# Start addresses of TensorE's moving operands in a fp32r encoder step

## The chip, the cores and the metric

One program on one core of a Trainium2 chip. The metric is the device time of one execution in microseconds (us), as the median of several runs; lower is better.

## What is computed

The reference is one layer of a hybrid streaming encoder, in float32, on 512 prompt frames and 32 sample frames (544 columns in all, called `ROWS`, kept as features by frames):

```python
mem_k, mem_v = split(rmsnorm(mem_prompt) @ w_mem_kv)          # 256 memory tokens
z = rmsnorm(x) @ w_in                                         # 2048 -> 4608
q_a, k_a, v_a, q_m, x_b, g_b = split(z)
o_a = band_attention(q_a, k_a, v_a)                           # 8 heads x 128
o_m = softmax_attend(q_m, mem_k, mem_v)                       # 4 heads x 128
o_b = rg_lru(causal_conv4(x_b)) * gelu(g_b)                   # 512 wide
x1 = x + concat(o_a, o_m, o_b) @ w_out                        # 2048 -> 2048
val, gate = split(causal_dwconv3(rmsnorm(x1) @ w_up))         # 2048 -> 2 x 6144
y = x1 + (gelu(gate) * val) @ w_down                          # 6144 -> 2048
```

It returns y, the new keys and values, and the last columns of the two convolutions (`f_conv` is that of the wide one: 96 tiles of 128 features, 4 numbers each).

## The kernel before

**High and low parts.** Float32 precision is had from fp32r matmuls: each operand is split into a high part (cast to fp32r) and a low part (what is left), and one product is three matmuls that add into the same PSUM bank: high weights by high columns, high weights by low columns, low weights by high columns. The weights are the stationary operand (128 x 128), the activations the moving one, always 272 columns (`HALF`) of 4 bytes, so one matmul reads 1,088 bytes in each partition. Every matmul has a weight load of its own.

**Stage one, about 60 to 780 us** (units of `w_in`, the attention, then `w_out`). The activations lie in `xh` and `xl`, `[P, 16, 544]` each. A unit makes one tile of 128 output features: for each of 16 steps k it issues six matmuls over both halves of the columns (c0, c1): L2321 high by high and L2322 high weights by low columns for c0, the same for c1, then L2324 low weights by high columns for c0 and c1. The last two units of `w_out` are the lines 2637 and 2645. Altogether 1,600 matmuls of each of the three kinds, and 192 in the last two units. Between them stand the attention's matmuls.

**Stage two, about 783 to 2,307 us** (up- and down-projection). It is a Strassen-like scheme with seven products of half-size blocks for each *cell* (`CELLS` = 80: 48 of the up-projection, then 32 of the down-projection, in four chunks of 8). `multiply(p, i)` issues product p of cell i: 8 steps in the up-projection (24 matmuls, lines 2688, 2689, 2690), 6 in the down-projection (18 matmuls):

```python
mm(out, w_high, high[:, k, :], ...)      # L2688
mm(out, w_high, low[:, k, :], ...)       # L2689
ins = mm(out, w_low, high[:, k, :], ...) # L2690
```

TensorE's order is written out by hand; within a cell it is products 5, 6, then 1 of the next cell, 7, 2 of the next, 4, 3. The weights come from a ring of three (`ring_h`, `ring_l`), which ScalarE (L1403) and VectorE (L1995) fill from the loaded pairs, one product ahead or more.

**Forms.** A *form* is the moving operand of one product, `[P, 8, 272]` in the up-projection. They are made once, from x1, and read 48 times. Products 1, 2, 3 read three blocks of x1 (`bh[0..2]`, `bl[0..2]`, tile `b_forms`); products 5, 6, 7, 4 read sums of blocks, `t1`, `t2`, `t3`, `t4`, which lie over `xh` and `xl`. In the trace their tiles are named t0 to t7: t0/t1 are the high and low part of `t3`, t2/t3 of `t2`, t4/t5 of `t1`, t6/t7 of `t4` (the trace leaves the number out). The down-projection's forms `[P, 6, 272]` are made per chunk, seven for each, and lie in ten *slots* `fh[n]`, `fl[n]`, used in turn.

**Addresses**, worked out from the allocations. 1,088 = 4 x 256 + 64, so from step to step a form's start moves by 64 modulo 256. A form is 8,704 = 34 x 256 bytes, a slot 13,056 = 51 x 256 bytes, of which the low part begins 6,528 = 25.5 x 256 behind the high part. `xh` is at 51,328 (128 mod 256), the tile's other end `xl` at the same residue; the ring of weights at 137,344 and 153,728 (both 128 mod 256); the region `overlay` at 177,120 (224 mod 256). Hence, before:

| moving operand | starts, mod 64 | low part against high part, mod 256 |
|---|---|---|
| `xh`, `xl` | 0 | same |
| the four t forms | 0 | same |
| the three b forms | 32 | same |
| slots 0, 1, 7, 8 (in `overlay`) | 32 | 128 apart |
| slots 2 to 6 (over `xh`, `xl`), 9 | 0 | 128 apart |

The other pieces that the change touches are `f_last` (the wide convolution's last columns, written by ScalarE, stored by one DMA on SP's queue at L892), `eps` and `zero` (constants of one column), and the waits of SP for the small outputs at the end.

Of the kernel before, what the change touches and what calls it, by code (L numbers as in the profile page):

```python
# [22 lines left out]
ALU = mybir.AluOpType  # L23
ACT = mybir.ActivationFunctionType
F32 = mybir.dt.float32
# [44 lines left out]
WARM = 11  # L70

# [57 lines left out]
def encoder(nc, xT, memT, cache_kT, cache_v, cache_mkT, cache_mv, params, rel_table, w_in,  # L129
            w_mem_kv, w_rg_a, w_rg_i, w_out, w_up, w_down,  # L130
            yT, kT_out, vT_out, mkT_out, mvT_out, b_conv_out, b_h_out, f_conv_out):
    with ExitStack() as ctx:
# [12 lines left out]
        def here():  # L145
            return -(-nc.sbuf_base // 32) * 32
# [3 lines left out]
        x_at = here()  # L150
        xh = sb("xh", [P, KT, ROWS], F32R)
        xl = sb("xl", [P, KT, ROWS], F32R)
# [8 lines left out]
        eps = sb("eps", [P, 1])  # L161
        zero = sb("zero", [P, 1])
# [56 lines left out]
        def over(name, shape, offset, dt=F32):  # L219
# [21 lines left out]
        assert overlay + 6 * form <= nc.sbuf_top, nc.sbuf_top - overlay  # L241
# [4 lines left out]
        s1_first = over("s1_first", [P, K8 * P], overlay + 5 * form)  # L246
        sum1 = over("sum1", [P, ROWS], overlay + 5 * form + 4 * K8 * P)
        sq1 = over("sq1", [P, ROWS], overlay + 5 * form + 4 * K8 * P + 4 * ROWS)
        t3h, t3l, t2h, t2l, t1h, t1l, t4h, t4l = (
            over(f"t{n}", [P, K8, HALF], x_at + n * form, F32R) for n in range(8))  # L250
# [11 lines left out]
        assert u_at + 24 * HALF + 4 * (3 * up_w + 2 * cv_w) <= rows_at + KT * ROWS * 4  # L262
# [9 lines left out]
        slot_at = [overlay, overlay + slot_size, x_at + 3 * slot_size, x_at + 2 * slot_size, x_at,  # L272
                   x_at + slot_size, x_at + 4 * slot_size, overlay + 2 * slot_size,
                   overlay + 3 * slot_size, u_at]
# [5 lines left out]
                 over("stage1", [P, 2, ROWS], x_at + 5 * slot_size)]  # L280
        y_rest = over("y_rest", [P, 2, ROWS], u_at + slot_size)
        assert u_at + slot_size + 8 * ROWS <= rows_at + KT * ROWS * 4 and 5 * slot_size + 8 * ROWS <= 8 * form
# [289 lines left out]
        def _(sp):  # L572
# [266 lines left out]
            for g in range(CELLS - 1):  # L839
# [72 lines left out]
            sp.wait_ge(small_out, 16 * 3)  # L912
# [136 lines left out]
        def _(act):  # L1049
# [312 lines left out]
            def hi_x1(k):  # L1362

                f, n = form_of(k)
                act.wait_ge(tile_read, U_OUT + k + 1)
                if f:
                    nc.scalar.mul(bh[:, 2, n, :], rows[:, k, HALF:ROWS], col("g_ffn", k)).then_inc(b22_hi, 1)
# [4 lines left out]
                nc.scalar.mul(bh[:, f, n, :], rows[:, k, 0:HALF], col("g_ffn", k)).then_inc(x1_hi, 1)  # L1372
# [82 lines left out]
            def tap_f(i, gate):  # L1455
# [11 lines left out]
                nc.scalar.copy(f_last[:, tile, :].rearrange("p (c n) -> p c n", c=2), lasts  # L1467
# [34 lines left out]
            nc.scalar.mul(bh[:, 1, n, :], rows[:, last, 0:HALF], col("g_ffn", last)).then_inc(x1_hi, 1)  # L1502
# [3 lines left out]
            nc.scalar.mul(bh[:, 2, n, :], rows[:, last, HALF:ROWS], col("g_ffn", last)).then_inc(b22_hi, 1)  # L1506
# [78 lines left out]
        def _(dve):  # L1585
# [392 lines left out]
            def lo_x1(k):  # L1978
# [3 lines left out]
                v.scalar_tensor_tensor(bl[:, f, n, :], rows[:, k, 0:HALF], col("g_ffn", k),  # L1982
                                       bh[:, f, n, :].bitcast(F32), ALU.mult, ALU.subtract
# [210 lines left out]
            v.tensor_tensor(bl[:, 2], rows[:, K8:KT, HALF:ROWS], bh[:, 2].bitcast(F32), ALU.subtract  # L2194
# [119 lines left out]
        def _(pe):  # L2314
# [340 lines left out]
            def multiply(p, i):  # L2655
# [22 lines left out]
                if i < FT:  # L2678
                    high, low = {1: (bh[:, 0], bl[:, 0]), 2: (bh[:, 1], bl[:, 1]), 3: (bh[:, 2], bl[:, 2]),
# [104 lines left out]
```

## Time and profile before

| | us |
|---|---|
| median of 3 runs (lowest, highest) | 2312.46 (2312.43, 2312.79) |
| span of the profiled execution | 2310.7 |
| TensorE busy, matmuls | 2303.2, 18,000 records |
| TensorE busy, weight loads | 2284.7 |
| VectorE, ScalarE, GpSimd busy | 1780.9, 1156.9, 307.2 |

The profile gives no time of its own for the execution besides its span; the span is 1.8 us under the median of the runs. Matmuls overlap: one takes about 288 ns from its start to its end, but the next starts some 125 ns after it, and this distance from start to start (the *spacing*) is what counts. It is read from the timeline, whose starts have a step of 0.01 us, over a product of 24 or 18 matmuls.

### The profile page before, as it was taken

The numbers are of one execution on the slowest core, as the hardware profiler recorded it, in microseconds if no ns is written. First come the engines' busy times: TensorE is split into PE (matmuls) and PEld (weight loads), VectorE is DVE, ScalarE is ACT, GpSimd is POOL, SyncE is SP. The second block draws the span as 40 slices with busy tenths as digits, with TensorE's granted clock in tenths as the row PEclk, the third lists the DMA queues.
The fourth block names the chain that finished last, engine by engine and source line by source line (L and its number), as shares of the span: only waits on it lengthen the run. The fifth ranks groups of instructions, "written<-read, shape, count | busy, mean of one in ns | idle before, by whom it ended". The sixth has DMA issues, their size and how long they took to land.

```text
span 2310.7 us, 44975 instructions
## 1 busy us (share of the span) xinstructions
PE 2303.2 (100%) x18000; PEld 2284.7 (99%) x18000; DVE 1780.9 (77%) x2410; ACT 1156.9 (50%) x1885; POOL 307.2 (13%) x258
## 2 busy tenths in 40 slices
PE   9999999999999999999999999999999999999999
PEld 8999999999999999999999999999999999999999
DVE  6788667665424888888888888888888988786876
ACT  4566454454322555555555455545555555454543
POOL 5100000000112111111121121111211110000000
PEclk9999999999999999999999999999999999999999
DMA  9522333332533434434343344343434678687864
GB/s 295 150 83 78 110 90 89 106 89 83 176 102 115 113 111 133 120 116 137 112 141 117 118 126 127 111 140 111 139 116 146 174 198 208 157 206 161 214 146 102
DMA packets 479142, 309.87 MB, mean 134 GB/s; under 512 B 10841, under 2 KB 457177, under 8 KB 478953
## 3 DMA queue, kind: packets, MB, share of 16 engines
q1 hardware_dynamic: 470520, 289.97, 42.6%
q0 software_dynamic: 8432, 17.27, 4.6%
q8 instruction: 132, 2.16, 0.4%
q14 instruction: 58, 0.47, 0.1%
HBM read 255.79 MB, written 53.51 MB: 134 GB/s over the span
## 4 chain that ended last, share of the span: by engine, by line
PE 63%; DVE 3%; issue 1%; ACT 0%; DMA 0%; DVEq 0%; ACTq 0%
PE out L2688 21%; PE out L2690 21%; PE out L2689 21%; DVE ring_l L1995 1%; DVE fl L2229 0%; DVE t L1988 0%; ACT ring_h L1403 0%; DVE pair L2022 0%; DVE s_buf L2005 0%; DVE out L2093 0%; DVE pair L2029 0%; DMA out_yT<-rows 0%; ACT t L1382 0%; DVE rows L2159 0%; DVE rows L2176 0%
## 5 line engine op out<-in xcount | busy, mean ns | idle before, releaser
L1995 DVE TENSOR_TENSOR ring_l<-pair,ring_h 128x1024 fp32r<-128x1024 f32 (+1 forms) x384 | 455.7, 1187 | 178.2 <-ACT ring_h L1403 178.1
L1403 ACT CAST ring_h<-pair 128x1024 fp32r<-128x1024 f32 (+1 forms) x384 | 383.0, 998 | 321.9 <-DVE pair L2022 228.0
L2688 PE MATMUL out<-t,ring_h 128*128 128x272 f32 x1536 | 443.8, 289 | 1.1 <-DVE ring_l L1995 0.6
L2690 PE MATMUL out<-t,ring_l 128*128 128x272 f32 x1536 | 444.1, 289 | 0.0
L2321 PE MATMUL out<-xh,wh 128*128 128x272 f32 x1600 | 442.7, 294 | 0.0
L2689 PE MATMUL out<-t,ring_h 128*128 128x272 f32 x1536 | 441.9, 288 | 0.0
L2322 PE MATMUL out<-xl,wh 128*128 128x272 f32 x1600 | 431.5, 288 | 0.0
L2688 PE MATMUL out<-fh,ring_h 128*128 128x272 f32 x1344 | 387.6, 288 | 2.3 <-DVE ring_l L1995 1.6
L2690 PE MATMUL out<-fh,ring_l 128*128 128x272 f32 x1344 | 387.5, 288 | 0.0
L2689 PE MATMUL out<-fl,ring_h 128*128 128x272 f32 x1344 | 386.3, 287 | 0.0
L2324 PE MATMUL out<-xh,wl 128*128 128x272 f32 x1600 | 331.8, 289 | 0.0
L2688 PE MATMUL out<-b_forms,ring_h 128*128 128x272 f32 x1152 | 331.7, 288 | 0.0
L2689 PE MATMUL out<-b_forms,ring_h 128*128 128x272 f32 x1152 | 330.6, 287 | 0.0
L2690 PE MATMUL out<-b_forms,ring_l 128*128 128x272 f32 x1152 | 330.0, 286 | 0.0
L2321 PEld LDWEIGHTS out<-xh,wh 128*128 128x128 f32 x1600 | 301.6, 188 | 2.1
L2322 PEld LDWEIGHTS out<-xl,wh 128*128 128x128 f32 x1600 | 301.0, 188 | 0.7
L2688 PEld LDWEIGHTS out<-t,ring_h 128*128 128x128 f32 x1536 | 289.2, 188 | 2.1 <-issue 1.7
L2689 PEld LDWEIGHTS out<-t,ring_h 128*128 128x128 f32 x1536 | 289.1, 188 | 0.0
L2690 PEld LDWEIGHTS out<-t,ring_l 128*128 128x128 f32 x1536 | 288.6, 188 | 0.0
L2688 PEld LDWEIGHTS out<-fh,ring_h 128*128 128x128 f32 x1344 | 253.4, 189 | 4.0 <-DVE fl L2229 2.0
L2689 PEld LDWEIGHTS out<-fl,ring_h 128*128 128x128 f32 x1344 | 252.9, 188 | 0.0
L2690 PEld LDWEIGHTS out<-fh,ring_l 128*128 128x128 f32 x1344 | 252.6, 188 | 0.0
(287 smaller groups left out, 3960.2 us busy)
## 6 DMA issues: line engine op xcount, KB each, us to landing
pair<-in_w_up SPq DMA_DIRECT2D x192, 512.0 KB, 3.9
raw<-in_w_in SPq DMA_DIRECT2D x36, 1024.0 KB, 5.5
pair<-in_w_down SPq DMA_DIRECT2D x64, 384.0 KB, 4.5
pair_d<-in_w_down SPq DMA_DIRECT2D x64, 384.0 KB, 4.5
h_forms<-fb SPq DMA_DIRECT2D x24, 816.0 KB, 6.0
fr<-h_forms SPq DMA_DIRECT2D x24, 816.0 KB, 6.7
out_yT<-stage POOLq DMA_DIRECT2D x31, 544.0 KB, 7.8
raw<-in_w_out SPq DMA_DIRECT2D x16, 1024.0 KB, 5.9
```

Source lines behind the costliest of these rows:

```text
L1403: nc.scalar.copy(ring_h[:, n % 3, 0:width(i)], weight_of(p, i)).then_inc(op_hi, 1)
L1995: v.tensor_tensor(ring_l[:, n % 3, 0:w], weight_of(p, i), ring_h[:, n % 3, 0:w].bitcast(F32), ALU.subtract).then_inc(op_lo, 1)
L2321: mm(dst, w_high, hs, start=first, stop=False)
L2322: mm(dst, w_high, ls, start=False, stop=False)
L2324: ins = mm(dst, w_low, hs, start=False, stop=last)
L2688: mm(out, w_high, high[:, k, :], start=opens and k == 0, stop=False, skip_group_check=True)
L2689: mm(out, w_high, low[:, k, :], start=False, stop=False, skip_group_check=True)
L2690: ins = mm(out, w_low, high[:, k, :], start=False, stop=k == tiles - 1, skip_group_check=True)
```

## The change

It moves buffers; no computation is changed, and the instructions on each engine stand in the same order but for one more DMA and one instruction's operands here and there.

- `xh` begins at a multiple of 256, and `xl` 128 beyond the residue of `xh`. A room of 320 bytes is left behind them.
- Each of the six b forms and eight t forms has an offset of its own, `B_FIRST` and `T_FIRST`.
- `overlay` begins at a multiple of 256; slots get 128 or 256 bytes of offset.
- To find the bytes, `eps` and `zero` become one tile, and `f_last` is cut in two at tile 52 and laid into unused ends of other buffers, so its store is two DMAs.
- As a result the buffers behind move too: the ring of weights goes from 128 to 64 mod 256.

The starts after it, worked out in the same way (step 0; each step adds 64):

| moving operand | high part, mod 256 | low part, mod 256 | starts, mod 64 (high, low) |
|---|---|---|---|
| `xh`, `xl` | 0 | 128 | 0, 0 |
| t3 form (t0/t1), product 7 | 0 | 32 | 0, 32 |
| t2 form (t2/t3), product 6 | 48 | 112 | 48, 48 |
| t1 form (t4/t5), product 5 | 112 | 112 | 48, 48 |
| t4 form (t6/t7), product 4 | 128 | 64 | 0, 0 |
| b forms of product 1 | 16 | 80 | 16, 16 |
| b forms of product 2 | 80 | 112 | 16, 48 |
| b forms of product 3 | 112 | 16 | 48, 16 |
| all ten slots | 0 or 128 | 128 apart | 0, 0 |

```diff
+F_SPLIT = 52
+B_FIRST = (16, 80, 80, 112, 112, 272)
+T_FIRST = (0, 32, 48, 112, 112, 112, 128, 320)
+X_ROOM = 320
...
-        x_at = here()
-        xh = sb("xh", [P, KT, ROWS], F32R)
-        xl = sb("xl", [P, KT, ROWS], F32R)
+        x_at = -(-here() // 256) * 256
+        xh = nc.alloc_sbuf_tensor_at("xh", [P, KT, ROWS], F32R, offset=x_at)
+        xl = nc.alloc_sbuf_tensor_at("xl", [P, KT, ROWS], F32R, offset=x_at + 4 * KT * ROWS + 128)
+        sb("x_room", [P, (x_at - here() + 8 * KT * ROWS + X_ROOM) // 4])
...
-        f_last = sb("f_last", [P, 2 * FT, 4])
-        overlay = nc.sbuf_base
+        overlay = -(-nc.sbuf_base // 256) * 256
...
-        b_forms = over("b_forms", [P, 3, 2, K8, HALF], overlay, F32R)
-        bh, bl = b_forms[:, :, 0], b_forms[:, :, 1]
+        def form_at(name, first):
+
+            lead = first % 32 // 4
+            t = over(name, [P, lead + K8 * HALF], first - 4 * lead, F32R)
+            return t[:, lead:].rearrange("p (k n) -> p k n", k=K8)
+        b_forms = [form_at(f"b{n}", overlay + n * form + B_FIRST[n]) for n in range(6)]
+        bh, bl = b_forms[0::2], b_forms[1::2]
...
         t3h, t3l, t2h, t2l, t1h, t1l, t4h, t4l = (
-            over(f"t{n}", [P, K8, HALF], x_at + n * form, F32R) for n in range(8))
+            form_at(f"t{n}", x_at + n * form + T_FIRST[n]) for n in range(8))
...
-        slot_at = [overlay, overlay + slot_size, x_at + 3 * slot_size, x_at + 2 * slot_size, x_at,
-                   x_at + slot_size, x_at + 4 * slot_size, overlay + 2 * slot_size,
-                   overlay + 3 * slot_size, u_at]
+        slot_at = [overlay, overlay + slot_size + 128, x_at + 3 * slot_size + 128, x_at + 2 * slot_size + 128,
+                   x_at, x_at + slot_size, x_at + 4 * slot_size + 256, overlay + 2 * slot_size + 256,
+                   overlay + 3 * slot_size + 256, u_at]
...
-                    sp.dma_start(f_conv_out, f_last[:]).then_inc(small_out, 16)
+                    sp.dma_start(f_conv_out[:, 0:F_SPLIT, :], f_last[0][:]).then_inc(small_out, 16)
+                    sp.dma_start(f_conv_out[:, F_SPLIT:, :], f_last[1][:]).then_inc(small_out, 16)
...
-            sp.wait_ge(small_out, 16 * 3)
+            sp.wait_ge(small_out, 16 * 4)
```

The only instruction that is added stands on SP's queue, in the down-projection's second chunk, between loads of `w_down`. Before (`pair` and `pair_d` are the weights' landing buffers, `fr` a reloaded form):

```order
285 L828 DMA fr_139<-h_forms 128x6x272
286 L793 DMA pair_d<-in_w_down 128x6x128 x2
287 L793 DMA pair_106<-in_w_down 128x6x128 x4
288 L892 DMA out_f_conv<-f_last 128x384
289 L793 DMA pair_d<-in_w_down 128x6x128 x4
```

and with the change:

```order
285 L845 DMA fr_148<-h_forms 128x6x272
286 L810 DMA pair_d<-in_w_down 128x6x128 x2
287 L810 DMA pair_113<-in_w_down 128x6x128 x4
288 L909 DMA out_f_conv<-f_last_123 128x208
289 L910 DMA out_f_conv<-f_last_124 128x176
290 L810 DMA pair_d<-in_w_down 128x6x128 x4
```

One store has become two smaller ones, ahead of the same loads.

## Rows read from the trace of the kernel before

**Rows 1.** The profile's page: span, busy times, granted TensorE clock in 40 slices (tenths)
```profile
span 2310.7 us, 44975 instructions
PE 2303.2 (100%) x18000; PEld 2284.7 (99%) x18000; DVE 1780.9 (77%) x2410; ACT 1156.9 (50%) x1885; POOL 307.2 (13%) x258
...
PEclk9999999999999999999999999999999999999999
```

**Rows 2.** The page's chain that ended last, as shares of the span
```profile
PE 63%; DVE 3%; issue 1%; ACT 0%; DMA 0%; DVEq 0%; ACTq 0%
```

**Rows 3.** Windows by stage: busy us (xinstructions) of each engine, clock, DMA share, GB/s
```profile
60.00:320.00 260.00, 260.00 (x1974) 254.16 (x1973) 195.58 (x365) 146.95 (x266) 8.50 (x8) 1.00 0.36 102
...
780.00:1800.00 1020.00, 1018.59 (x8111) 1017.32 (x8110) 885.41 (x1113) 535.96 (x875) 182.41 (x142) 1.00 0.42 127
1800.00:2311.00 511.00, 505.95 (x4024) 504.26 (x4022) 406.04 (x493) 256.95 (x378) 44.94 (x38) 1.00 0.69 171
```

**Rows 4.** Waits of TensorE, longest in total first: us, times, longest us
```profile
PE out L2688 <- DVE ring_l L1995: 2.3, 6, 1.3
```

**Rows 5.** TensorE's costliest groups: busy us, mean ns of one (matmuls overlap), idle time before
```profile
L2690 PE MATMUL out<-t,ring_l 128*128 128x272 f32 x1536 | 444.1, 289 | 0.0
...
L2321 PE MATMUL out<-xh,wh 128*128 128x272 f32 x1600 | 442.7, 294 | 0.0
...
L2688 PE MATMUL out<-fh,ring_h 128*128 128x272 f32 x1344 | 387.6, 288 | 2.3 <-DVE ring_l L1995 1.6 <-DVE stage L2058 0.3 <-DVE fl L2229 0.3
...
L2688 PE MATMUL out<-b_forms,ring_h 128*128 128x272 f32 x1152 | 331.7, 288 | 0.0
```

**Rows 6.** Timeline of TensorE, one cell of the up-projection, products' first matmuls: start us, duration us
```profile
1340.24 0.29 PE L2688 MATMUL out<-t,ring_h 128*128 128x272 f32 x1
...
1343.26 0.29 PE L2688 MATMUL out<-t,ring_h 128*128 128x272 f32 x1
...
1346.29 0.29 PE L2688 MATMUL out<-b_forms,ring_h 128*128 128x272 f32 x1
...
1349.28 0.29 PE L2688 MATMUL out<-t,ring_h 128*128 128x272 f32 x1
...
1352.30 0.29 PE L2688 MATMUL out<-b_forms,ring_h 128*128 128x272 f32 x1
...
1355.30 0.29 PE L2688 MATMUL out<-t,ring_h 128*128 128x272 f32 x1
...
1361.31 0.29 PE L2688 MATMUL out<-t,ring_h 128*128 128x272 f32 x1
```

**Rows 7.** Timeline of TensorE, down-projection, first matmuls of slots 2, 3, 0, 4, 1, 5
```profile
1886.06 0.29 PE L2688 MATMUL out<-fh,ring_h 128*128 128x272 f32 x1
...
1888.32 0.29 PE L2688 MATMUL out<-fh,ring_h 128*128 128x272 f32 x1
...
1890.55 0.29 PE L2688 MATMUL out<-fh,ring_h 128*128 128x272 f32 x1
...
1892.83 0.29 PE L2688 MATMUL out<-fh,ring_h 128*128 128x272 f32 x1
...
1895.09 0.29 PE L2688 MATMUL out<-fh,ring_h 128*128 128x272 f32 x1
...
1897.34 0.29 PE L2688 MATMUL out<-fh,ring_h 128*128 128x272 f32 x1
```

**Rows 8.** Timeline of TensorE, a unit of w_out, first matmuls three steps apart
```profile
702.25 0.29 PE L2321 MATMUL out<-xh,wh 128*128 128x272 f32 x1
...
704.52 0.29 PE L2321 MATMUL out<-xh,wh 128*128 128x272 f32 x1
```

**Rows 9.** Timeline of TensorE: first of three 512-column matmuls, and the next after them
```profile
265.35 0.39 PE L2481 MATMUL out<-prob_high,v_high 128*128 128x512 f32 x1
...
266.05 0.33 PE L2481 MATMUL out<-prob_high,v_high 128*128 128x384 f32 x1
```

More of the change, by code:

```diff
@@ L261, in encoder @@
         ub = over("ub", [P, 3 * up_w + 2 * cv_w], u_at + 24 * HALF)
-        assert u_at + 24 * HALF + 4 * (3 * up_w + 2 * cv_w) <= rows_at + KT * ROWS * 4
+        f_last = [over("f_last0", [P, F_SPLIT, 4], wl_at + 12 * K8 * P + 12 * HALF),
+                  over("f_last1", [P, 2 * FT - F_SPLIT, 4], u_at + 24 * HALF + 4 * (3 * up_w + 2 * cv_w))]
+        assert 12 * K8 * P + 12 * HALF + 16 * F_SPLIT <= 8 * 16 * P
+        assert u_at + 24 * HALF + 4 * (3 * up_w + 2 * cv_w) + 16 * (2 * FT - F_SPLIT) <= rows_at + KT * ROWS * 4
         val_at, gate_at = (0, up_w), 2 * up_w
@@ L279, in encoder @@
         stage = [over("stage0", [P, 2, ROWS], rows_at + 16 * K6 * P),
-                 over("stage1", [P, 2, ROWS], x_at + 5 * slot_size)]
+                 over("stage1", [P, 2, ROWS], x_at + 5 * slot_size + 256)]
         y_rest = over("y_rest", [P, 2, ROWS], u_at + slot_size)
-        assert u_at + slot_size + 8 * ROWS <= rows_at + KT * ROWS * 4 and 5 * slot_size + 8 * ROWS <= 8 * form
+        assert u_at + slot_size + 8 * ROWS <= rows_at + KT * ROWS * 4 and 5 * slot_size + 256 + 8 * ROWS <= 8 * form + X_ROOM
         xc, ga, gi, dec, tan = (rows[:, n, :] for n in range(5))
@@ L1366, in hi_x1 @@
                 if f:
-                    nc.scalar.mul(bh[:, 2, n, :], rows[:, k, HALF:ROWS], col("g_ffn", k)).then_inc(b22_hi, 1)
+                    nc.scalar.mul(bh[2][:, n, :], rows[:, k, HALF:ROWS], col("g_ffn", k)).then_inc(b22_hi, 1)
                 if k == 0:
@@ L1371, in hi_x1 @@
                     act.wait_ge(small_out, 16 * 2)
-                nc.scalar.mul(bh[:, f, n, :], rows[:, k, 0:HALF], col("g_ffn", k)).then_inc(x1_hi, 1)
+                nc.scalar.mul(bh[f][:, n, :], rows[:, k, 0:HALF], col("g_ffn", k)).then_inc(x1_hi, 1)
             def scale_x1(k):
@@ L1466, in tap_f @@
                 lasts = ub[:, n:n + 2 * (DEC + CF - 1)].rearrange("p (c n) -> p c n", c=2)[:, :, 0:CF - 1]
-                nc.scalar.copy(f_last[:, tile, :].rearrange("p (c n) -> p c n", c=2), lasts
+                nc.scalar.copy(f_last[tile >= F_SPLIT][:, tile % F_SPLIT, :].rearrange("p (c n) -> p c n", c=2), lasts
                                ).then_inc(f_kept, 1)
@@ L1501, in _ @@
             act.wait_ge(tile_read, U_OUT + last + 1)
-            nc.scalar.mul(bh[:, 1, n, :], rows[:, last, 0:HALF], col("g_ffn", last)).then_inc(x1_hi, 1)
+            nc.scalar.mul(bh[1][:, n, :], rows[:, last, 0:HALF], col("g_ffn", last)).then_inc(x1_hi, 1)
             act.wait_ge(tile_ready, U_END)
@@ L1505, in _ @@
             hi_t(t2h[:, 0:T4_FIRST, :], rows[:, 0:T4_FIRST, 0:HALF])
-            nc.scalar.mul(bh[:, 2, n, :], rows[:, last, HALF:ROWS], col("g_ffn", last)).then_inc(b22_hi, 1)
+            nc.scalar.mul(bh[2][:, n, :], rows[:, last, HALF:ROWS], col("g_ffn", last)).then_inc(b22_hi, 1)
             act.wait_ge(sums_x1, last)
@@ L2193, in _ @@
             dve.wait_ge(means_ready, N_X1ROWS + 1)
-            v.tensor_tensor(bl[:, 2], rows[:, K8:KT, HALF:ROWS], bh[:, 2].bitcast(F32), ALU.subtract
+            v.tensor_tensor(bl[2][:], rows[:, K8:KT, HALF:ROWS], bh[2][:].bitcast(F32), ALU.subtract
                             ).then_inc(b22_lo, 1)
@@ L2678, in multiply @@
                 if i < FT:
-                    high, low = {1: (bh[:, 0], bl[:, 0]), 2: (bh[:, 1], bl[:, 1]), 3: (bh[:, 2], bl[:, 2]),
+                    high, low = {1: (bh[0], bl[0]), 2: (bh[1], bl[1]), 3: (bh[2], bl[2]),
                                  5: (t1h, t1l), 6: (t2h, t2l), 7: (t3h, t3l), 4: (t4h, t4l)}[p]
```

18 lines of the change are left out of this document (10 added, 8 removed).

## The prediction

> **What bounds the kernel now.** I read the page first: the matmuls are busy for 2303.2 of 2310.7 us, and the granted clock is at its full level, 2.4 GHz, in all 40 slices [rows 1]. The chain that ended last is TensorE for 63% of the span by the profile's count and VectorE for 3% [rows 2]. The windows by stage say the same more sharply: over the stretches of the projections the matmuls cover all but 1.4 and 5.1 us, while VectorE, the next engine, has 885.4 of 1020 and 406.0 of 511 us [rows 3]. The longest wait of TensorE in total is 2.3 us in six pieces, for VectorE's low parts [rows 4]. So nobody feeds TensorE too late; the time is the number of its matmuls by their spacing. Nearly all are of one kind: fp32r, 272 columns, 4,992 over `xh` and `xl`, 4,608 over the t forms, 3,456 over the b forms and 4,032 over the slots, 17,088 together, from the counts of the groups [rows 5] by three. At 2310.7 us one nanosecond of spacing is worth 17.1 us, 0.74%.
>
> 272 columns at 2.4 GHz are 113.3 ns. The spacing is longer, and it isn't the same everywhere. In a cell of the up-projection the seven products of 24 matmuls stand 3.02 (t1), 3.03 (t2), 2.99 (b), 3.02 (t3) and 3.00 us (b) apart, then two in 6.01 [rows 6]: 125.8, 126.3, 124.8, 125.8 and 125.0 ns for a matmul, each row good to about 0.3 ns. I take 126.0 for t1 and t2, 125.8 for t3 and t4, 124.9 for the b forms. In the down-projection the products of 18 take 2.26 (slot 2), 2.23 (slot 3), 2.28 (slot 0), 2.26 (slot 4) and 2.25 us (slot 1) [rows 7], that is 125.6, 123.9, 126.7, 125.6 and 125.0 ns. In a unit of `w_out` 18 matmuls take 2.27 us, 126.1 ns [rows 8]. The same shape, the same engine clock, no wait, and yet 123.9 to 126.7 ns: what differs between these groups is where the operand begins. The excess grows with the columns: three matmuls of 512 take 0.70 us, 233 ns each against 213.3 [rows 9], so it is the reading of the moving operand that runs some 9% below one column a cycle, with a part that the start decides.
>
> The Trainium skill ("TensorE: Matmul & The Clock Gate", Back-to-back issue gap) gives N / 2.4 plus about 2.5 ns as the gap between warm matmuls, 115.8 ns for 272 columns, whatever their address. This trace does not agree for fp32r: no product above comes under 123.9, and equal column counts differ by 2.8.
>
> **The change part by part.** The additions first. One more DMA on SP's queue, two `memset` operands in one tile, `f_last` in two tiles: TensorE waits for none of these, the store of `f_last` lands in the middle of the down-projection, and SP's loads behind it have the ring's lead; both bounds are 0, up to one longest wait of 1.3 us [rows 4]. I take 0. ScalarE and VectorE write a form once and TensorE reads it 48 times, so a slower write at an odd address has no price that shows; the cover is VectorE's 13% of free time in the up-projection [rows 3], and a TensorE faster by 1 or 2% does not use it up.
>
> What remains is the spacing. No row shows a start at an odd multiple of 16, nor the ring of weights at 64 instead of 128 mod 256, so every term is bounded by the fastest and slowest product that the trace has, 123.9 and 126.7 ns [rows 7], and the values are chosen by the nearest row.
>
> - `xh`, `xl`: low part moved 128 away from the high part, starts still on 64. The rows with just this are slots 2, 3 and 4, 125.6, 123.9 and 125.6, on average 125.0 ns, against 126.1 now. 4,992 matmuls by -1.1 ns: **-5.5 us** (bounds -11.0 and +3.0).
> - t2 and t1: from starts on 64 to odd multiples of 16. The nearest row off the 64 grid with high and low near together is that of the b forms, 124.9, against 126.0 (the mean of 3.02 and 3.03 us). 2,304 by -1.1: **-2.5 us** (-4.8, +1.6).
> - t3 and t4: still on multiples of 32, low part moved by 32 and by 192. Half of the way from 125.8 to 124.9, 2,304 by -0.45: **-1.0 us** (-4.4, +2.1).
> - b forms: from odd multiples of 32 to odd multiples of 16. They are already off the grid of 64; between their own row, 124.9, and the fastest, 123.9, I take a fifth: 3,456 by -0.2: **-0.7 us** (-3.5, +6.2).
> - Slots 0, 1, 7, 8: they go from odd multiples of 32 to multiples of 64, from 2.28 and 2.25 us, mean 2.265, to the mean of slots 2, 3 and 4, 2.25. These four serve 11 of the 28 forms, each for 8 cells: 88 products by -0.015: **-1.3 us**. The other slots keep their residues but follow other neighbours, and slots 2 and 4 against 3 (2.26, 2.23) show that alike slots can differ: for all 224 products by -0.02 or +0.025 the bounds are -4.5 and +5.6.
> - Attention, norms and memory part, about 900 records, mostly other shapes: the operands keep to 32 or better, 0.
>
> The sum is -5.5 - 2.5 - 1.0 - 0.7 - 1.3 = **-11.0 us**: 2310.7 becomes 2299.7 for the profiled execution, and with the 1.8 us by which the median of the runs stands above that span, **2301.5**. All bounds at once would be -28 and +19, 2284 and 2331.
>
> **The rivals.** *The reading is freed further.* An odd multiple of 16 would set the moving operand's reads out of step with those of the weights, and part of the 9% goes. For: an excess of some 12 ns is there to be had (126 less 113.3), and within the slots 128 bytes of difference already give the fastest product. Against: no product in the trace is under 123.9. If the 5,760 matmuls that get such starts (b, t1, t2) fell from 125.3 to 123.0, they would give -13 in place of the -3.2 above: 2291.
>
> *Nothing but a shuffle.* The excess may be a cost of the column count, and the differences those of the rhythm in which one product leaves the next. For: slots 2 and 3 have the same residues (128 and 0) and take 2.26 and 2.23 us [rows 7]; this no rule on starts explains. Then gains in one form come back in the next, and the time stays within 2312 +/- 4. The Trainium skill ("Advanced Engine Details and Errata", SBUF Cachelines) has lines of 16 bytes in SBUF with full speed for further hits in the same line. All starts before and after are multiples of 16, so by that rule each matmul touches the same 68 lines and the change does nothing, 2312.5; that the trace has b and t forms 1 ns apart although both begin on such a line speaks against it.
>
> *Slower: the weights' side.* Every matmul reads a weight tile while it streams, and the ring moves by 64 bytes against all forms. The order of good and bad residues may be one of differences between the two addresses; a residue that is good now may then meet a bad partner. For: slot 0, whose high part stands at 224 mod 256 before the weights' 128, is slowest at 126.7. Against: all four residues of 64 are run through in four steps in any form, so a shift by 64 merely begins elsewhere. Its price, if all forms off the slots end at the slowest row: x +3.0, t +3.7, b +6.2, in all +13; at half of that, 2319. It decides as soon as the mean spacing rises by 0.27 ns. The Trainium skill ("TensorE: Matmul & The Clock Gate", Step-by-step: what each phase is for) says that moving operand and weight load have separate read ports into SBUF, so that the one takes nothing from the other; by it this rival can't be. No row here shows a matmul without its weight load, so the trace does not decide it.
>
> **How the numbers follow.** A measurement of this kernel tells 0.2%, 4.6 us, from no change. The forecast's own case, 2296 to 2307, has 0.45; the freed reading, around 2291, 0.2; the shuffle, 2308 to 2316, 0.18; slower, around 2319, 0.17. So faster 0.65, the same 0.18, slower 0.17. The predicted time is that of the likeliest, 2301.5. The range leaves out the last twentieth of the freed reading, which would need all forms at the fastest row, and most of the slower case: 2286 to 2315.
>
> **What would show it.** In the changed profile the matmuls must still fill the span, at the full clock and with waits of a few us. Right would be: 18 matmuls of `w_out` in 2.25 us and not 2.27; the products of t1 and t2 at 3.00 where they stood at 3.02 and 3.03; slots 0 and 1 no slower than their neighbours; b near 2.99. If b, t1 and t2 fall below 2.95, the freed reading is right and the terms for odd multiples of 16 were too small. If `w_out` stays at 2.27, the 128 bytes between the parts do nothing outside the slots. If a product's time goes down and its successor's up by as much, it is the shuffle. Wrong in kind would be a new wait: L2688 waiting longer for `ring_l`, or SP late with a load behind its second store.

## The result and the profile after

The changed kernel takes 2307.47 us against 2312.55 for the kernel before in the same comparison, a ratio of 0.9977 with a 95% interval of 0.9969 to 0.9985. That is 5.1 us, 0.2%, faster, where 11.0 us were forecast. One of the eleven executions of the changed kernel took 4,561.92 us, for no reason that is known; the median is 2307.36 without it, and the ratio goes by the others alone. The profiled execution has a span of 2305.0 us, 5.7 less than before.

The page looks as before in everything but TensorE's busy time, 2296.9 for 2303.2 us [rows 1]; the other engines' times are the same to 0.6 us:

```profile
span 2305.0 us, 44976 instructions
...
PE 2296.9 (100%) x18000; PEld 2278.5 (99%) x18000; DVE 1780.4 (77%) x2410; ACT 1157.4 (50%) x1885; POOL 307.6 (13%) x258
...
PEclk9999999999999999999999999999999999999999
```

The longest wait of TensorE is the one of before, 2.3 us in six pieces [rows 4]; here the line has another number:

```profile
PE out L2706 <- DVE ring_l L2013: 2.3, 6, 1.3
```

So nothing new is waited for, and the time went where it was looked for, into the spacing. The timeline tells in which stage. The first matmul of stage two starts at 783.86 us before (first fence) and at 780.27 after (second; columns: start us, duration us, engine, line, names, shapes):

```profile
783.86 0.29 PE L2688 MATMUL out<-b_forms,ring_h 128*128 128x272 f32 x1
```

```profile
780.27 0.29 PE L2706 MATMUL out<-b,ring_h 128*128 128x272 f32 x1
```

Stage one gave 3.6 us in this pair of profiles. (The mark itself is good to 1.5 us only: in seven runs below with the same stage one it stands between 780.86 and 781.77 us. The spacing is the surer measure: 4.3 ns less for a step of six matmuls, averaged over the 587 steps that follow one another without anything between, which would be 3.4 us in 800 steps.) From the first to the last matmul of the up-projection it is 1018.28 us for 1019.26, and in the down-projection 517.96 for 519.03: 1.0 and 1.1 us. In stage one three steps of six matmuls (L2339 to L2342) take 2.26 us where they took 2.27 [rows 8]; over twelve steps it is 9.02 against 9.08:

```profile
694.51 0.28 PE L2339 MATMUL out<-xh,wh 128*128 128x272 f32 x1
...
696.77 0.29 PE L2339 MATMUL out<-xh,wh 128*128 128x272 f32 x1
```

A cell of the up-projection, first matmuls of the products 5 (t1), 6 (t2), 1 (b), 7 (t3), 2 (b), 4 (t4), 3 (b) and of the next 5, to be held against [rows 6]:

```profile
1357.16 0.28 PE L2706 MATMUL out<-t,ring_h 128*128 128x272 f32 x1
...
1360.15 0.29 PE L2706 MATMUL out<-t,ring_h 128*128 128x272 f32 x1
...
1363.17 0.29 PE L2706 MATMUL out<-b,ring_h 128*128 128x272 f32 x1
...
1366.19 0.29 PE L2706 MATMUL out<-t,ring_h 128*128 128x272 f32 x1
...
1369.18 0.29 PE L2706 MATMUL out<-b,ring_h 128*128 128x272 f32 x1
...
1372.18 0.29 PE L2706 MATMUL out<-t,ring_h 128*128 128x272 f32 x1
...
1375.18 0.29 PE L2706 MATMUL out<-b,ring_h 128*128 128x272 f32 x1
...
1378.20 0.28 PE L2706 MATMUL out<-t,ring_h 128*128 128x272 f32 x1
```

The distances are 2.99, 3.02, 3.02, 2.99, 3.00, 3.00 and 3.02 us. The t forms stood at 3.02, 3.03, 3.02 and 3.02, so each of them has gained; the three b forms were at 3.00 and now take 3.02, 3.00 and 3.02. In nanoseconds, from the trace's starts, a cell takes 21,047 in place of 21,067: the four t products gave 71, the three b products took 51 back.

In the down-projection (slots 2, 3, 0, 4, 1, 5, as in [rows 7]) slot 0 is down from 2.28, and two values are left, 2.26 for slots that begin at 128 and 2.24 for those at 0 mod 256 (slot 0 is 2.245, as its successor begins elsewhere):

```profile
1881.61 0.29 PE L2706 MATMUL out<-fh,ring_h 128*128 128x272 f32 x1
...
1883.87 0.29 PE L2706 MATMUL out<-fh,ring_h 128*128 128x272 f32 x1
...
1886.13 0.29 PE L2706 MATMUL out<-fh,ring_h 128*128 128x272 f32 x1
...
1888.38 0.29 PE L2706 MATMUL out<-fh,ring_h 128*128 128x272 f32 x1
...
1890.62 0.29 PE L2706 MATMUL out<-fh,ring_h 128*128 128x272 f32 x1
...
1892.88 0.29 PE L2706 MATMUL out<-fh,ring_h 128*128 128x272 f32 x1
```

The extra store on SP's queue is issued at 1941.6 us, 0.6 us behind the first, and nobody waits for it.

### The profile page after: what moved, and what is told of

The parts are those of the page before. It is cut to its first block, busy times and chain, and to the rows that moved or that the text cites. A ratio compares the mean times of both kernels' runs of the same rounds, so it can differ in the third digit from the quotient of the medians.

```text
span 2305.0 us, 44976 instructions
## 1 busy us (share of the span) xinstructions
PE 2296.9 (100%) x18000; PEld 2278.5 (99%) x18000; DVE 1780.4 (77%) x2410; ACT 1157.4 (50%) x1885; POOL 307.6 (13%) x258
## 4 chain that ended last, share of the span: by engine, by line
PE 95%; DVE 3%; issue 1%; ACT 0%; DMA 0%; SPq 0%; DVEq 0%; ACTq 0%
PE out L2706 21%; PE out L2707 21%; PE out L2708 21%; PE out L2339 9%; PE out L2342 9%; PE out L2340 9%; PE out L2350 2%; PE out L2452 1%; DVE ring_l L2013 1%; DVE fl L2247 0%; PE out L2545 0%; PE out L2434 0%; ACT ring_h L1421 0%; DMA pair<-in_w_up 0%; DVE t L2006 0%
## 5 line engine op out<-in xcount | busy, mean ns | idle before, releaser
L2339 PE MATMUL out<-xh,wh 128*128 128x272 f32 x1600 | 439.4, 294 | 0.0
L2706 PE MATMUL out<-b,ring_h 128*128 128x272 f32 x1152 | 332.2, 288 | 0.0
L2707 PE MATMUL out<-b,ring_h 128*128 128x272 f32 x1152 | 331.9, 288 | 0.0
L2708 PE MATMUL out<-b,ring_l 128*128 128x272 f32 x1152 | 331.1, 287 | 0.0
L2342 PE MATMUL out<-xh,wl 128*128 128x272 f32 x1600 | 330.6, 288 | 0.0
L2339 PEld LDWEIGHTS out<-xh,wh 128*128 128x128 f32 x1600 | 301.0, 188 | 2.1
```

Source lines behind the costliest of these rows:

```text
L2339: mm(dst, w_high, hs, start=first, stop=False)
L2342: ins = mm(dst, w_low, hs, start=False, stop=last)
L2706: mm(out, w_high, high[:, k, :], start=opens and k == 0, stop=False, skip_group_check=True)
L2707: mm(out, w_high, low[:, k, :], start=False, stop=False, skip_group_check=True)
L2708: ins = mm(out, w_low, high[:, k, :], start=False, stop=k == tiles - 1, skip_group_check=True)
```

## The experiments

"Ring" is the ring of weights. All times of single products are distances of starts in the trace; a product's most frequent value is meant, and it repeats to 1 ns in nearly all of its 48 or so occurrences. A sum of such values can miss the time of a whole cell, start to start, by 2 ns. A "cell" is the seven products of the up-projection.

Theory A (*partners*): only the distance between a moving operand and the weights it meets counts. Theory B (*own starts*): the operand's own residue counts and the ring doesn't. Theory C (*rhythm*): a product's time also depends on how the one before leaves TensorE's reading. All runs but 8 and 12 are single executions. They are compared by the spacing, since ends of stages move by 1 us and more from run to run.

**1. The ring alone back at 128 mod 256.**

```diff
-X_ROOM = 320
+X_ROOM = 384
```

> The changed kernel with the room behind xh and xl 64 bytes larger: the ring of weights lies at 128 mod 256, as before the change, and every moving operand stays where the change put it. In the changed kernel the products of 24 matmuls take 3.02, 3.00, 3.02 us (b forms of products 1, 2, 3), 3.00, 3.01, 2.99, 3.00 us (t3, t2, t1, t4), the slots 2.24 (starts at 0 mod 256) or 2.26 us (at 128). If the distance from a moving operand to the weights decides (partners), these numbers all move by 0.01 to 0.03 us a product, the slots at 128 become the faster ones, and the time moves by up to 5 us either way. If the moving operand's own start decides, nothing moves by more than 0.003 us a product and the span stays at 2305.

Span 2307.0. The b products took 3.016, 3.006, 3.004, the t products (t3, t2, t1, t4) 2.992, 3.012, 2.998, 3.005: a cell of 21.033 us, 14 ns less than in the changed kernel, 0.7 us over 48 cells. The third of the b products, first matmul to the next product's, takes 3.00 us where the changed kernel has 3.02:

```profile
1356.26 0.29 PE L2706 MATMUL out<-b,ring_h 128*128 128x272 f32 x1
...
1359.26 0.29 PE L2706 MATMUL out<-t,ring_h 128*128 128x272 f32 x1
```

A step of stage one takes 0.7530 us for 0.7513 (1.4 us over 800 steps; the mark of stage two stands 2.4 us later, at 782.71). In the last eight cells of the down-projection slots that begin at 128 have become the faster ones, 2.243 us against 2.247 and 2.257. Own starts falls: none of the moving operands had moved.

**2. Everything 64 bytes higher.**

```diff
-        x_at = -(-here() // 256) * 256
+        x_at = -(-here() // 256) * 256 + 64
...
-        overlay = -(-nc.sbuf_base // 256) * 256
+        overlay = -(-(nc.sbuf_base - 64) // 256) * 256 + 64
```

> The changed kernel with xh, xl, the t forms, the b forms, the overlay and the ring of weights all 64 bytes higher: every distance between them as in the changed kernel, every residue mod 256 another. Partners: products as in the changed kernel within 0.003 us, span 2305. Own starts: the products' times change, by up to 0.03 us each. A slot outside this shift (slot 9, beside the rows) would change alone under partners.

All seven products are within 1 ns of the changed kernel's, every residue being another. The product that run 1 had brought to 3.00 us:

```profile
1354.77 0.29 PE L2706 MATMUL out<-b,ring_h 128*128 128x272 f32 x1
...
1357.79 0.28 PE L2706 MATMUL out<-t,ring_h 128*128 128x272 f32 x1
```

Slot 9, the one operand that did not move along, changed from 2.260 to 2.278 or 2.234 us. Slot 0 did move along, and yet took 2.269 in place of 2.240 us where it is read right behind slot 9. **10. Everything 32 bytes higher** (the same edit with 32):

> The changed kernel with xh, xl, the forms, the slots of both regions and the ring all 32 bytes higher. Shifted by 64 the products' times stayed the same to 1 ns. If only distances count, they do so again: 3.020, 2.999, 3.022, 2.996, 3.014, 2.993, 3.002 us, slots 2.240 and 2.260, span 2305. If the grid of 64 bytes in SBUF counts beside the distance, the products move by 0.005 to 0.03 us each.

Again the same seven products (3.020, 2.999, 3.022, 2.996, 3.014, 2.993, 3.002 us); only the slots, of which slot 9 stayed, vary (2.240 to 2.269). In the last eight cells, which do not use slot 9, the slots take 2.260 and 2.240 us in the changed kernel and in both shifted ones. With the first run this is the answer on partners: distances from the weights count, addresses do not.

**3. The b forms back at 224, high and low alike.**

```diff
-B_FIRST = (16, 80, 80, 112, 112, 272)
+B_FIRST = (224, 224, 224, 224, 224, 224)
```

> The changed kernel with all six b forms starting at 224 mod 256, high and low alike, as before the change; ring at 64. If the odd multiples of 16 made the b forms slow (3.02, 3.00, 3.02 us where they had 3.00 each), they go back to 2.997 and the span falls by 48 x 0.05 = 2.3 us to 2302.7. If it is the ring at 64 that made them slow, they stay at 3.00 to 3.02 and the span at 2305.

Span 2306.0, neither of the two. The b products took 3.006, 3.006, 2.997, together 32 ns less; but the t products, untouched, took 39 ns more (3.010, 3.014, 3.011, 3.009). A cell was 21.053 us. So the odd multiples of 16 under the b forms cost the b products 32 ns and gave their successors 39. This is the rhythm.

**4. Stage one's 128 bytes and the t forms' offsets undone.**

```diff
-T_FIRST = (0, 32, 48, 112, 112, 112, 128, 320)
+T_FIRST = (0, 0, 0, 0, 0, 0, 128, 128)
...
-        xl = nc.alloc_sbuf_tensor_at("xl", [P, KT, ROWS], F32R, offset=x_at + 4 * KT * ROWS + 128)
+        xl = nc.alloc_sbuf_tensor_at("xl", [P, KT, ROWS], F32R, offset=x_at + 4 * KT * ROWS)
```

> The changed kernel without the 128 bytes between xh and xl and with the t forms at 0 (t4 at 128), high and low alike. If the 128 bytes gave stage one its 3.6 us, a step of w_out goes back from 0.752 to about 0.757 us; if it was the ring's move, it stays at 0.752. For the t forms likewise: back to 3.02 and 3.03 us each (+0.08 us a cell, +4 us) if their own starts did it, or still near 3.00 if the ring did. Both undone: span about 2313.

Span 2310.4, where about 2313 were expected. The t products went to 3.025, 3.027, 3.028 and 3.029; the cell to 21.127 us, 80 ns up, though the b products won 23. A step of stage one took 0.7522 us. It had 0.7556 before the change and 0.7513 after it, so most of stage one's gain is there without the 128 bytes.

**9. The buffers' new places without the forms' offsets** (experiments 3 and 4 together). It is not the ring's move alone: the region of `xh`, `xl` and the t forms stands 128 lower mod 256 than before the change, and the ring 64 lower. What counts by runs 1, 2 and 10 is the distance above the weights, mod 256. It was 0 for `xh`, `xl` and the t forms and 96 for the b forms; here it is 192 for `xh`, `xl`, t1, t2 and t3, 64 for t4 and 160 for the b forms.

```diff
-B_FIRST = (16, 80, 80, 112, 112, 272)
-T_FIRST = (0, 32, 48, 112, 112, 112, 128, 320)
+B_FIRST = (224, 224, 224, 224, 224, 224)
+T_FIRST = (0, 0, 0, 0, 0, 0, 128, 128)
...
-        xl = nc.alloc_sbuf_tensor_at("xl", [P, KT, ROWS], F32R, offset=x_at + 4 * KT * ROWS + 128)
+        xl = nc.alloc_sbuf_tensor_at("xl", [P, KT, ROWS], F32R, offset=x_at + 4 * KT * ROWS)
```

> The changed kernel with b forms at 224, t forms at 0 (t4 at 128) and xl at the residue of xh, high and low alike everywhere, as before the change; what is left of the change is the ring 64 lower mod 256 and the slots. Before, a cell took 21.069 us and a step of stage one 0.7556. With the t forms so and the b forms as changed a cell took 21.127 us. If the ring's move is harmless for the forms, the cell comes back to 21.07; if it costs, 21.09 to 21.15, so that the new offsets won more than they seem (they first had to make good the ring). Stage one stays at 0.752 a step, slots at 2.24 and 2.26. Span about 2310 to 2313.

Span 2311.2. First matmul of a cell and of the next, in the timeline:

```profile
1361.56 0.29 PE L2706 MATMUL out<-t,ring_h 128*128 128x272 f32 x1
...
1382.71 0.29 PE L2706 MATMUL out<-t,ring_h 128*128 128x272 f32 x1
```

21.15 us, at the upper end of what was expected. That is 86 ns a cell more than before the change, 4.1 us in 48, while a step of stage one takes 0.7522 us: 3.4 ns less than before, 2.7 us over its 800 steps. The chain for a cell is now complete:

| from | to | ns a cell | us in 48 |
|---|---|---|---|
| before, 21,067 | ring and regions moved (run 9), 21,153 | +86 | +4.1 |
| run 9 | t forms' offsets (run 3), 21,053 | -100 | -4.8 |
| run 3 | b forms' offsets (changed), 21,047 | -6 | -0.3 |

The parts do not simply add up: without the t forms' offsets those of the b forms give 26 ns (run 9 to run 4) and not 6, and with all offsets in place 64 bytes of the ring are worth 14 ns (run 1).

**5. A series of addresses by itself.** Behind the last product, into an unused bank, over a buffer of its own:

```diff
+            pe.wait_ge(op_lo, OPS + 5)
+            LOW = 9216
...
+            def one(w, low, m, n, cols):
+                ring = ring_l if low else ring_h
+                mm(slots[3][0:cols, 0, 0:n], ring[:, 0, w // 4:w // 4 + cols], probe[:, m // 4:m // 4 + n],
+                   start=True, stop=True, skip_group_check=True)
+            for d in list(range(0, 256, 16)) + [4, 8, 24]:
+                for k in range(24):
+                    one(k % 8 * 512, 0, d, 272, P)
...
```

> The changed kernel, and behind its last product some 7,700 further fp32r matmuls into an unused PSUM bank, over a buffer that nobody else touches, with chosen addresses (they add about 0.9 ms and leave the results alone). Series: one fixed start (all 16 multiples of 16 below 256, and 4, 8, 24) against weights at 64 mod 256; the same weight tile 24 times; 128 to 512 columns; weight tiles of 32 and 64 columns in place of 128; the products' pattern (high, low, high, next step 1088 further) for starts 0, 16, 32, 48 mod 64 and the low part 0 to 240 further; the pattern of stage one. Partners (moving reads collide with weight reads): the spacing repeats with the distance of the two addresses, has a spread of some ns over the 16 starts, and falls to about 115 ns with weight tiles of 32 columns, which need a quarter of the reads. If the 9% over 113.3 ns belongs to the moving operand alone, it stays at 123 to 127 ns with narrow weights. In the products' pattern I expect low parts 128 apart at starts on 64 near 124.3 ns (2240 / 18), high and low alike there near 126, and the three b patterns of the changed kernel near 125.8 (3020 / 24), 125.0 and 125.9.

There were 6,360 such matmuls. Each series settles after some ten of them into a figure that repeats after a few, with a mean of 123.3 to 127.3 ns by its start. The first series begins after a pause of 6 us, and its matmuls stand 226.7 ns apart while the clock is at the lower level (columns of this row: window, its length, TensorE, weight loads, VectorE, ScalarE, GpSimd, clock, DMA share, GB/s):

```profile
2310.00:2313.50 3.50, 3.48 (x15) 3.48 (x16) 0.00 (x0) 0.00 (x0) 0.00 (x0) 0.50 0.00 0
```

That is 272 columns at 1.2 GHz and nothing over: the excess belongs to the full clock. Three series of 272 columns, the last 14 matmuls of each; the time from the first start to the last is the duration less the 0.29 us of the last one, over 13:

```profile
2319.02 1.94 PE L2739 MATMUL out<-probe,ring_h 128*128 128x272 f32 x14
```

```profile
2346.15 1.89 PE L2739 MATMUL out<-probe,ring_h 128*128 128x272 f32 x14
```

```profile
2428.09 1.89 PE L2739 MATMUL out<-probe,ring_h 128*32 128x272 f32 x14
```

The first starts at 32 mod 256 and takes 126.9 ns, the second at 176, 123.1. The third is the first again with a weight tile of 32 columns in place of 128: 123.1. (Each is good to 1 ns; the trace's starts give 126.7, 123.3 and 123.3.) At a start of 64 it was 126.7 against 124.5. So narrower weight tiles save 2 to 3 ns. That this is their reads is likely, not shown, as such a matmul also writes 32 partitions of PSUM and not 128. The expected 115 ns did not come: some 10 ns of the excess over 113.3 stay with a quarter of the weight reads. In the products' pattern the 64 pairs of offsets ran from 123.9 (start 16, low part 224 further) to 126.8 ns, stage one's pattern from 123.9 (16 and 96; 48 and 0) to 126.8; the changed kernel's stage one, 0 and 128, is at 125.3. The changed kernel's three b patterns were at 124.7, 124.5 and 125.0, in place 125.8, 125.0 and 125.9: the table of single pairs doesn't give the time in company.

**6 to 8. Offsets after that table.** Run 6 has the first line of this alone. Run 7 moves the t forms too and sets ring and regions 128 higher mod 256, so that of the other distances only slot 9's changes. Run 8 has stage one's offsets as well (the lines of `xh` and `xl`):

```diff
-B_FIRST = (16, 80, 80, 112, 112, 272)
-T_FIRST = (0, 32, 48, 112, 112, 112, 128, 320)
-X_ROOM = 320
+B_FIRST = (16, 240, 272, 496, 528, 752)
+T_FIRST = (0, 32, 64, 112, 112, 112, 144, 368)
+X_ROOM = 576
...
-        x_at = -(-here() // 256) * 256
+        x_at = -(-(here() - 128) // 256) * 256 + 128
-        xh = nc.alloc_sbuf_tensor_at("xh", [P, KT, ROWS], F32R, offset=x_at)
-        xl = nc.alloc_sbuf_tensor_at("xl", [P, KT, ROWS], F32R, offset=x_at + 4 * KT * ROWS + 128)
+        xh = nc.alloc_sbuf_tensor_at("xh", [P, 4 + KT * ROWS], F32R, offset=x_at)
+        xh = xh[:, 4:].rearrange("p (k n) -> p k n", k=KT)
+        xl = nc.alloc_sbuf_tensor_at("xl", [P, 4 + KT * ROWS], F32R, offset=x_at + 4 * KT * ROWS + 96)
+        xl = xl[:, 4:].rearrange("p (k n) -> p k n", k=KT)
...
-        overlay = -(-nc.sbuf_base // 256) * 256
+        overlay = -(-(nc.sbuf_base - 128) // 256) * 256 + 128
```

> The changed kernel with the b forms alone moved: high parts at 16 mod 256, low parts at 240. In the long series of the earlier run this pair (start 16, low part 224 further) was the fastest of 64, 123.9 ns a matmul, where the pairs of the changed kernel had 124.7 to 125.6. If a product's time is that of its own pair, the three b products go from 3.020, 2.999, 3.022 to 2.975 us each and the span falls by 48 x 0.116 = 5.6 us to 2299.5. If what the neighbours do matters as much (the rhythm in which a product is entered), the b products get 2.98 to 3.01, the t products move by up to 0.02 us although nothing of theirs changed, and the gain is 1 to 4 us.

> As the run with the b forms at 16 and 240, and the t forms after the table of the long series too: t3 at 0 and 32, t2 at 64 and 112, t1 at 112 and 112, t4 at 144 and 112 (16 and 224 further, as the b forms). Own pairs: 2.99, 2.99, 3.01, 2.975 us for t3, t2, t1, t4; together with b a cell of 20.89 us in place of 21.05, span 2297. Neighbours: 2300 to 2305.

> As the last, and xh at 16 mod 64 with xl 96 further, the fastest pair of the series in stage one's pattern (123.9 ns against 125.3 for the changed kernel's 0 and 128). A step of w_out goes from 0.7513 to 0.7435 us if own pairs decide and the time falls by another 6 us (2292 to 2294 for the median); if the fillers between the steps reset the rhythm, by 2 to 3 us. Against the kernel before the ratio is 0.991 to 0.992, or 0.995 with neighbours.

Run 6: span 2305.0, a gain in the cell of 7 ns, 0.3 us in all, less than either case had expected. The b products took 2.986, 2.993 and 3.000, but t4, which had not been touched, went from 3.002 to 3.033 and t1 from 2.993 to 3.016. The timeline of its cell shows the 3.03 between the sixth row and the seventh:

```profile
1357.69 0.29 PE L2706 MATMUL out<-t,ring_h 128*128 128x272 f32 x1
...
1360.71 0.29 PE L2706 MATMUL out<-t,ring_h 128*128 128x272 f32 x1
...
1363.72 0.29 PE L2706 MATMUL out<-b,ring_h 128*128 128x272 f32 x1
...
1366.71 0.29 PE L2706 MATMUL out<-t,ring_h 128*128 128x272 f32 x1
...
1369.71 0.29 PE L2706 MATMUL out<-b,ring_h 128*128 128x272 f32 x1
...
1372.70 0.31 PE L2706 MATMUL out<-t,ring_h 128*128 128x272 f32 x1
...
1375.73 0.29 PE L2706 MATMUL out<-b,ring_h 128*128 128x272 f32 x1
...
1378.73 0.29 PE L2706 MATMUL out<-t,ring_h 128*128 128x272 f32 x1
```

Run 7: cell 20.973, span 2302.2. Run 8: 2300.16 us, ratio to the kernel before 0.9947 (0.9933 to 0.9960), 4.0 us less than run 7. A step of stage one takes 0.7468 us on average, for 0.7513. In the last units of `w_out` steps of 0.748 and 0.738 us take turns; where the attention's matmuls stand between, most stay at 0.75. Stage two begins at 777.11 us.

**11. Whole cells by themselves.** 32 sets of offsets, each for two cells in the kernel's order, and some series of column counts, behind the last product as in run 5.

> The changed kernel and behind its last product about 12,000 further matmuls over a buffer of their own (some 1.5 ms more): 240 to 304 columns at four starts; stage one's pattern with the 544 columns cut as 272 + 272 and as 256 + 288; then 32 whole cells of seven products in the kernel's order, each twice, with 32 sets of offsets, the first that of the last kernel (cell measured 20.974 us in place), the second that of the changed kernel (21.047 us). If the time of a cell follows from the seven pairs, the order of products and the ring alone, these two come out at 20.97 and 21.05 us here too, although nothing else runs; if VectorE's, ScalarE's or DMA's traffic has a part in it, they come out faster. The other 30 are chosen from the table of single pairs, which would put them all near 20.92 us; with neighbours they spread from 20.85 to 21.1. On columns: if the reading goes in frames, 256 columns take 113 to 120 ns as before and 272 take 123 to 127, a step of more than 16 / 272; 256 + 288 would then cost less than 272 + 272 (250 ns) only if 288 stays under 130.

Here VectorE, ScalarE and the DMA engines are still, as the window over the series shows (busy us of TensorE, weight loads, VectorE, ScalarE and GpSimd, clock, DMA share, GB/s):

```profile
2320.00:3700.00 1380.00, 1380.00 (x11035) 1380.00 (x11034) 0.00 (x0) 0.00 (x0) 0.00 (x0) 1.00 0.00 1
```

The second cell of the first two sets, first matmul and first matmul behind it:

```profile
2441.07 0.29 PE L2773 MATMUL out<-probe,ring_h 128*128 128x272 f32 x1
...
2462.04 0.29 PE L2773 MATMUL out<-probe,ring_h 128*128 128x272 f32 x1
...
2483.11 0.28 PE L2773 MATMUL out<-probe,ring_h 128*128 128x272 f32 x1
...
2504.15 0.29 PE L2773 MATMUL out<-probe,ring_h 128*128 128x272 f32 x1
```

20.973 and 21.047 us, to the nanosecond what the same offsets took in the running kernels. So the traffic of the other engines has no part in it. What ran before has: the first cell of a pair, behind another set's, differs from the second by up to 30 ns. The other 30 sets spread from 20.914 to 21.073 us around a mean of 20.999, where the table of pairs had them all alike. The changed kernel's own set was one of the slowest. As for columns, 14 matmuls each of 256 and 288 at a start of 0:

```profile
2323.99 1.81 PE L2773 MATMUL out<-probe,ring_h 128*128 128x256 f32 x14
...
2371.47 2.03 PE L2773 MATMUL out<-probe,ring_h 128*128 128x288 f32 x14
```

117.7 and 133.1 ns. The same 24 matmuls of 256 columns, with the same addresses, had settled at 113.3 ns in run 5, behind matmuls of 192 columns in place of 240 (its last 14):

```profile
2392.95 1.75 PE L2739 MATMUL out<-probe,ring_h 128*128 128x256 f32 x14
```

And 272 columns at a start of 64 kept 126.7 ns in run 5 and 125.2 here. So addresses alone do not fix the time of a short series: more than one figure can repeat, and what ran before is the likely chooser. (The two runs were on different chips, but the kernel's own seven products take the same to 1 ns in both.) Six matmuls of stage one's pattern took 750.0 ns cut as 272 + 272 and 740.1 ns as 256 + 288. This was not tried in the kernel.

**12. The fastest of these cells in the kernel,** as an edit of run 8:

```diff
-B_FIRST = (16, 240, 272, 496, 528, 752)
-T_FIRST = (0, 32, 64, 112, 112, 112, 144, 368)
+B_FIRST = (0, 304, 464, 496, 576, 624)
+T_FIRST = (0, 32, 32, 64, 80, 80, 272, 416)
```

> The version with xh at 16 mod 64 and xl 96 further (2300.2 us, cell 20.974 us), with the offsets of the fastest of the 30 further cells that were measured by themselves: b forms at 0, 304, 464, 496, 576, 624 and t forms at 0, 32, 32, 64, 80, 80, 272, 416. By itself this cell took 20.914 us. If a cell measured by itself holds in place, the products take 2.996, 2.986, 2.986, 2.979, 2.984, 2.986, 2.997 us in the order 5, 6, 1, 7, 2, 4, 3, and the time falls by 48 x 0.060 = 2.9 us to 2297.3. If something beside the addresses has a part, it stays at 2300 or goes up.

2297.96 us, ratio to the kernel before 0.9938 (0.9925 to 0.9952), the fastest version here; against run 8, 2.2 us in the medians and 2.3 in the spans (2296.0 for 2298.3), where 2.9 were expected; from the first matmul of the up-projection to the last it is 2.6. The cell in place:

```profile
1351.20 0.29 PE L2708 MATMUL out<-t,ring_h 128*128 128x272 f32 x1
...
1354.19 0.29 PE L2708 MATMUL out<-t,ring_h 128*128 128x272 f32 x1
...
1357.18 0.29 PE L2708 MATMUL out<-b,ring_h 128*128 128x272 f32 x1
...
1360.16 0.29 PE L2708 MATMUL out<-t,ring_h 128*128 128x272 f32 x1
...
1363.14 0.29 PE L2708 MATMUL out<-b,ring_h 128*128 128x272 f32 x1
...
1366.13 0.29 PE L2708 MATMUL out<-t,ring_h 128*128 128x272 f32 x1
...
1369.11 0.28 PE L2708 MATMUL out<-b,ring_h 128*128 128x272 f32 x1
...
1372.11 0.29 PE L2708 MATMUL out<-t,ring_h 128*128 128x272 f32 x1
```

20.91 us, as measured alone: 2.99, 2.99, 2.98, 2.98, 2.99, 2.98 and 3.00.

## Why the prediction was right and wrong

**What bounds the kernel** was read rightly: span, waits and clock stayed, and every microsecond came out of the spacing. That the additions cost nothing held too.

**Direction right, size off by more than a half.** The terms against what they measured, in us of the profiled execution:

| term | forecast | measured |
|---|---|---|
| stage one | -5.5 | -3.6 (-3.4 by the steps) |
| t1 and t2 | -2.5 | -1.8 (24 + 13 ns, times 48) |
| t3 and t4 | -1.0 | -1.7 (21 + 14 ns) |
| b forms | -0.7 | +2.4 (23 + 2 + 25 ns) |
| slots | -1.3 | -1.1 |

Two steps failed. The first is the b term: from the b forms' own row and the fastest product it took a small gain, and it came out with the other sign, +2.4 us in place of -0.7. The second lies beneath it and under stage one: each value was chosen by the operand's own start, from the nearest row, and the distance to the weights got no term, only a rival. The ring went from 128 to 64 and the region of `xh` from 128 to 0, so every row that served as a model stood at another distance than the operand had after the change. Run 9 shows what these moves alone did: +4.1 us in the up-projection and -2.7 in stage one. The t forms' offsets, -4.8 us, had to make good the former before they could win. Of stage one's gain the 128 bytes between the parts gave only 0.7 us by the steps (0.7522 to 0.7513), 0.15 ns a matmul and not the 1.1 that were taken from the slots' rows; these rows differed in other things as well. So that stage one's term came out at two thirds of its size is luck: most of the gain came from the moves, which the term did not hold.

**The excess is no rate.** From 233 ns for 512 columns the prediction inferred that the moving operand is read some 9% below one column a cycle. In run 5 the excess over the columns at 2.4 GHz settled at 13.3 ns for 320 columns, at 13.3 or 14.6 for 384 and at 13.3 or 20 for 512, by the start: it does not grow in step with the columns. The gap of N / 2.4 plus 2.5 ns that the prediction quotes is in that section of the Trainium skill ("TensorE: Matmul & The Clock Gate", Back-to-back issue gap) the gap of a matmul by itself. For a stream of weight loads and matmuls it states a measured 131 ns at 512 columns, and this case's streams took 226.7 to 233.3.

**The slots** came out near the forecast, and run 1, with the ring where it was, has them at 2.236 to 2.259 us: the 2.28 is gone without the ring's help.

**The rivals.** *The weights' side* was right as a mechanism: shifts of everything by 64 or 32 change no product of the up-projection (runs 2 and 10), a shift of the ring does (run 1). Its argument "against", that a shift by 64 merely begins elsewhere, was mistaken, and its price, for ring and regions together, was +4.1 us where its full case had +13, with a gain in the other stage. The Trainium skill ("TensorE: Matmul & The Clock Gate", Step-by-step: what each phase is for) has separate read ports for the two operands, so that the weight load takes no read bandwidth from the running matmul. Run 1, where 64 bytes of the weights' place changed single products by up to 18 ns of 3.02 us, and run 5, where a narrower weight tile saved 2.2 to 3.4 ns a matmul, do not agree that the one leaves the other alone. *The shuffle* was right in part: a product's gain came back as its successors' loss, in run 3 more than in full (32 ns against 39), in run 6 all but 7 ns. But sums of cells do differ, by 0.16 us among 30. The Trainium skill ("Advanced Engine Details and Errata", SBUF Cachelines) has 16-byte lines, by which nothing would change; the kernel before and run 9 have all their starts on such lines and stand 86 ns a cell apart, so the lines are not what decides here. *The freed reading* did not come: no series of 272 columns settled under 123.3 ns.

**Open.** Shown is that the distance between the two operands' addresses and the order in which distances follow each other set the spacing. What is carried from one matmul to the next, so that a start's effect lasts for ten of them and a product's time depends on the one before, no run shows; nor why some 10 ns above 113.3 remain at the full clock and none at the lower one.

## What to carry to other kernels

Where TensorE is the bound and its waits are gone, compare the start-to-start time of equal matmuls group by group; over half a per cent can lie in where the operands begin. Whatever moves one buffer moves those behind it: list the distance of each moving operand from its weights, mod 256, before and after, and give each a term. Do not choose such offsets one operand at a time; issue the whole repeating sequence by itself, at least twice in a row, with many sets of offsets in one run, and take the best by its second round (here it told the time in place to the nanosecond).

## What the runs showed of the hardware

- fp32r matmuls back to back, each with its weight load, with the clock at 2.4 GHz: 272 columns take 123.3 to 127.3 ns, not 113.3, by their start relative to the weights and by what ran before; at 512 columns it is 226.7 to 233.3 ns, at 256 columns 113.3 to 120.0 (run 5).
- With the clock at 1.2 GHz 272 columns take 226.7 ns, exactly a column a cycle (run 5, first series).
- At 128 and 192 columns the spacing is 111.7 ns in both cases (run 5), at 240 columns 111.7 to 112.4 (run 11): up to there it is not the columns that set it. That the load of the 128-column weight tile does is likely, but no run had a narrower tile there.
- A cell of 168 matmuls that repeats takes the same nanoseconds whether VectorE, ScalarE and the DMA engines are at work or idle (20.973 and 21.047 us in both cases). A short series need not: with the same addresses 24 matmuls of 256 columns settled at 113.3 ns in run 5 and at 117.7 in run 11.
- Starts at 4, 8 and 24 mod 256 were no better than multiples of 16: 126.8, 126.7 and 127.3 ns (run 5).
